# Weights of a feed-forward stage as bf16 copies in device memory, and its chunks in reverse

### Which function is being tuned?

```python
x = x + gate1 * (concatenate([att, h_m]) @ w_out)
hff = rms_norm(x, g_norm2) * (1.0 + scale2) + shift2
gte, up = split(hff @ w_ffn_in, 2)          # w_ffn_in (1024, 2 * 2816)
x = x + gate2 * ((silu(gte) * up) @ w_ffn_out)   # w_ffn_out (2816, 1024)
return rms_norm(x, g_final)
```

### Which lines change?

Both FFN weights are first copied, with conversion, into bf16 tensors in device memory (`wfi_s`, `wfo_s`): twelve copies on GpSimd's queue, one per quarter of steps 12 to 14. Plain loads then bring them to SBUF: `Wfi` on ScalarE's queue, two pieces at the end of the last own step and six during stage B, `Wfo` on SyncE's queue at the start of the FFN. The FFN takes the chunks in the reverse order (0 to 15), so that its first three are the last three of stage B and still lie in `xb_ring`; these three are neither stored nor loaded. VectorE's wait for the final gain goes from the start of the FFN to its first use, and some FFN tiles get other places.

```diff
@@ -212,6 +212,8 @@
     th_s = dscr("th_s", [8, 128, 2, 512], F32)
     at_s = dscr("at_s", [NT, 128, 4, 128], BF16)
     x1_s = dscr("x1_s", [NT, 128, D], F32)
+    wfi_s = dscr("wfi_s", [8, 128, 2 * DFF], BF16)
+    wfo_s = dscr("wfo_s", [128, NFC, D], BF16)
 
     base = (nc.sbuf_base + 31) // 32 * 32
     M = Mem(nc, base, nc.sbuf_usable_end - base)
@@ -397,21 +399,25 @@
     thl_ring.append(M.tile("thl1", [128, 512], F32))
 
     at(wfo_mark)
+    hfT_ring = M.ring("hfT", 2, [128, 8, 256], BF16)
+    assert M.top <= xs_mark
+    at(xs_mark + 3 * 4096)
+    x1_ring = xb_ring[::-1] + [M.tile("x1r", [128, D], F32)]
     Wfo = M.tile("Wfo", [128, NFC, D], BF16)
-    x1_ring = M.ring("x1r", 4, [128, D], F32)
+    gu = M.tile("gu", [128, NFC, 256], BF16)
     xf_ring = M.ring("xf", 2, [128, D], F16)
-    hfT_ring = M.ring("hfT", 2, [128, 8, 256], BF16)
-    gu = M.tile("gu", [128, NFC, 256], BF16)
-    sg_ring = M.ring("sg", 3, [128, 256], F32)
-    sf_ring = M.ring("sf", 4, [128, 4], F32)
-    so_ring = M.ring("so", 2, [128, 4], F32)
+    sg_ring = M.ring("sg", 2, [128, 256], F32)
     assert M.top <= over1_mark
     at(z3_mark)
     tt_ring = M.ring("tt", 2, [128, D], F32)
     oo_t = M.tile("oo", [128, D], F32)
     gfin_t = M.tile("gfin", [128, D], F32)
+    sf_ring = M.ring("sf", 4, [128, 4], F32)
+    so_ring = M.ring("so", 2, [128, 4], F32)
     at(spT_mark)
     g2row = M.tile("g2row", [128, D], F32)
+    sg_ring.append(M.tile("sg2", [128, 256], F32))
+    assert M.top <= phase_mark
     at(z3_mark)
     dg2 = M.tile("dg2", [128, 8, 128], F32)
 
@@ -500,6 +506,7 @@
         s_endB = sem("endB")
 
         s_cB = sem("constsB_loaded")
+        d_wfi = sem("ffn_weights_copied")
         s_dg = sem("diag")
         s_gm = sem("gate_spread")
         s_gr = sem("gate_row")
@@ -1108,6 +1115,9 @@
                     own_gates(key[1] - 12)
                 if key == ("q", 15, 3):
                     finish(79)
+                    act.wait_ge(d_wfi, 16 * 12)
+                    load_wfi(0)
+                    load_wfi(1)
 
             for g in range(8):
                 square(g)
@@ -1140,6 +1150,13 @@
                     act.wait_ge(s_mm["g1"], 1)
                 act.activation(out=qe_t.rearrange("p (a b) d -> p a (b d)", a=2), in_=pairs[ev.slot[key]], func=AF.Exp,
                                bias=lnq).then_inc(s_rd["bq"], 1)
+                if k in (0, 1, 3, 5, 7, 9):
+                    load_wfi(2 + (0, 1, 3, 5, 7, 9).index(k))
+
+            def load_wfi(p):
+                if p == 4:
+                    act.wait_ge(s_endA, 5)
+                act.dma_start(out=Wfi[p], in_=wfi_s[p]).then_inc(s_wfi, 16)
 
             def E(key):
                 k = k_of(key[1])
@@ -1203,7 +1220,10 @@
             act.wait_ge(s_endB, 5)
 
             def fnorm(c):
-                act.wait_ge(s_x1[c % 4], 32 + 16 * (c // 4 + 1))
+                if c < 3:
+                    act.wait_ge(s_rd["op"], NT - c)
+                else:
+                    act.wait_ge(s_x1[c % 4], 32 + 16 * ((c + 1) // 4))
                 if c >= 2:
                     act.wait_ge(s_mm["xt"], 64 + 2 * (c // 2))
                 act.activation(out=xf_ring[c % 2], in_=x1_ring[c % 4], func=AF.Square, accum_out=sf_ring[c % 4][:, 0:1]).then_inc(s_sq, 1)
@@ -1639,10 +1659,11 @@
 
             def final(c):
                 dve.wait_ge(s_ors, 2 * c + 2)
+                if c == 0:
+                    dve.wait_ge(s_const, 64 + 16)
                 dve.scalar_tensor_tensor(out=oo_t, in0=x1_ring[c % 4], scalar=so_ring[c % 2][:, 2:3], in1=gfin_t, op0=ALU.mult,
                                          op1=ALU.mult).then_inc(s_oo, 1)
 
-            dve.wait_ge(s_const, 64 + 16)
             hfT(0)
             for gi in range(NT // 2):
                 for f in range(NFC):
@@ -1763,6 +1784,14 @@
             def k_of(n):
                 return NT - 1 - n
 
+            def k(key):
+                p = 4 * (key[1] - 12) + key[2]
+                if 0 <= p < 8:
+                    pool.dma_start(out=wfi_s[p], in_=w_fi[:, p, :]).then_inc(d_wfi, 16)
+                elif 8 <= p < 12:
+                    f = slice((0, 6, 12, 17)[p - 8], (6, 12, 17, 22)[p - 8])
+                    pool.dma_start(out=wfo_s[:, f, :], in_=w_fo[:, f, :]).then_inc(d_wfi, 16)
+
             def q(key):
                 if key == ("q", 15, 3):
                     pool.wait_ge(s_mm["q"], 16)
@@ -1792,11 +1821,6 @@
                 qv = qTb_ring[g % 2][:, :, (n % 4) * 128:(n % 4) * 128 + 128]
                 pool.tensor_tensor(out=qt_ring[k % 2].rearrange("p (g h) t -> p g h t", g=2), in0=bc(qv.unsqueeze(1), [128, 2, 4, 128]),
                                    in1=qe_t.rearrange("p (g h) t -> p g h t", g=2), op=ALU.mult).then_inc(s_qt, 1)
-                if k in (0, 1, 3, 4, 6, 7, 9, 10):
-                    p = (0, 1, 3, 4, 6, 7, 9, 10).index(k)
-                    if p == 4:
-                        pool.wait_ge(s_endA, 5)
-                    pool.dma_start(out=Wfi[p], in_=w_fi[:, p, :]).then_inc(s_wfi, 16)
 
             def kvb(key):
                 n = key[1]
@@ -1815,7 +1839,7 @@
                 pool.wait_ge(s_ars, 32 + 2 * k + 1)
                 pool.tensor_tensor(out=st[:, 8:12], in0=st[:, 4:8], in1=mhalf[:, 0:4], op=ALU.pow).then_inc(s_ars, 1)
 
-            step = {"v": v, "hx": hx, "sc": sc, "aT": aT, "q": q, "endA": endA, "bq": bq, "kvb": kvb, "rs": rs}
+            step = {"v": v, "hx": hx, "sc": sc, "aT": aT, "k": k, "q": q, "endA": endA, "bq": bq, "kvb": kvb, "rs": rs}
             for key in ev.order:
                 if key[0] in step:
                     step[key[0]](key)
@@ -1844,8 +1868,6 @@
                 pool.wait_ge(s_dr, 2 * c + 2)
                 pool.tensor_tensor(out=x1_ring[c % 4], in0=tt_ring[c % 2], in1=x1_ring[c % 4], op=ALU.add).then_inc(s_x2, 1)
 
-            pool.dma_start(out=Wfo[:, 0:11, :], in_=w_fo[:, 0:11, :]).then_inc(s_wfo, 16)
-            pool.dma_start(out=Wfo[:, 11:22, :], in_=w_fo[:, 11:22, :]).then_inc(s_wfo, 16)
             fnorm(0)
             fnorm(1)
             for gi in range(NT // 2):
@@ -2003,7 +2025,8 @@
                 if k in (3, 7):
                     load_group((k + 5) // 4)
                 sp.wait_ge(s_rd["op"], k + 1)
-                sp.dma_start(out=x1_s[k], in_=xb_ring[q % 3]).then_inc(d_x1[q % 3], 16)
+                if k < 13:
+                    sp.dma_start(out=x1_s[k], in_=xb_ring[q % 3]).then_inc(d_x1[q % 3], 16)
                 if k + 3 < NT:
                     load_chunk(k + 3)
                 if q + 3 < 8 + NT:
@@ -2014,7 +2037,7 @@
                 if key[0] in step:
                     step[key[0]](key)
             for i in range(3):
-                n = len([k for k in range(NT) if (8 + k) % 3 == i])
+                n = len([k for k in range(13) if (8 + k) % 3 == i])
                 sp.wait_ge(d_x1[i], 16 * n)
             sp.sem_inc(s_endB, 1)
             sp.wait_ge(s_endB, 5)
@@ -2022,17 +2045,15 @@
             def load_x1(c):
                 if c >= 4:
                     sp.wait_ge(s_oo, c - 3)
-                sp.dma_start(out=x1_ring[c % 4], in_=x1_s[c]).then_inc(s_x1[c % 4], 16)
-
-            load_x1(0)
-            load_x1(1)
+                sp.dma_start(out=x1_ring[c % 4], in_=x1_s[NT - 1 - c]).then_inc(s_x1[c % 4], 16)
+
+            load_x1(3)
             sp.dma_start(out=gfin_t, in_=gfin_b).then_inc(s_const, 16)
-            load_x1(2)
-            load_x1(3)
+            sp.dma_start(out=Wfo[:, 0:11, :], in_=wfo_s[:, 0:11, :]).then_inc(s_wfo, 16)
+            sp.dma_start(out=Wfo[:, 11:22, :], in_=wfo_s[:, 11:22, :]).then_inc(s_wfo, 16)
             for c in range(NT):
                 sp.wait_ge(s_oo, c + 1)
-                n = NT - 1 - c
-                sp.dma_start(out=out[n * 128:(n + 1) * 128, :], in_=oo_t).then_inc(d_out, 16)
+                sp.dma_start(out=out[c * 128:(c + 1) * 128, :], in_=oo_t).then_inc(d_out, 16)
                 if c + 4 < NT:
                     load_x1(c + 4)
             sp.wait_ge(d_out, 16 + 16 * NT)
```

### What does the profiler show before the change?

The page is one execution under the profiler, slowest core; times in us unless marked ns, Lnnn a source line. Parts: engine busy times, 40 slices in busy tenths (PEclk is TensorE's granted clock), DMA queues, the critical chain, the costliest instruction groups (busy, mean ns, idle before and its releaser), DMA issues.

```text
span 1424.0 us, 26633 instructions; the slowest of 8 cores (1407.8 to 1424.0 us)
## 1 busy us (share of the span) xinstructions
PE 1097.4 (77%) x9280; PEld 815.2 (57%) x9280; DVE 659.4 (46%) x1233; ACT 571.9 (40%) x1145; POOL 538.2 (38%) x469
## 2 busy tenths in 40 slices
PE   0468799889986677763475547359999999999996
PEld 0347678677654454532344435147768678687683
DVE  3447688785655456366454536223223222232221
ACT  1467577675544555454354335212213112122121
POOL 2417677666355344436443324302312123122201
PEclk9979899999999998986588879769999999999998
DMA  9945975332311101115599886580101101011000
GB/s 295 267 157 189 205 217 186 135 119 90 104 45 38 56 33 73 75 40 144 158 197 235 221 198 160 133 166 2 60 1 61 47 14 60 1 61 60 1 31 30
DMA packets 44674, 155.40 MB, mean 109 GB/s; under 512 B 4992, under 2 KB 12800, under 8 KB 41472
## 3 DMA queue, kind: packets, MB, share of 16 engines
q1 hardware_dynamic: 41376, 125.76, 26.9%
q0 software_dynamic: 2592, 23.74, 10.4%
q10 hardware_dynamic: 576, 4.19, 0.9%
HBM read 146.33 MB, written 31.09 MB: 125 GB/s over the span
## 4 chain that ended last, share of the span: by engine, by line
PE 57%; DMA 10%; issue 10%; DVE 9%; ACT 8%; POOL 5%; DVEq 0%; SPq 0%; ACTq 0%; POOLq 0%
PE psum L893 22%; PE psum L915 11%; PE psum L603 7%; DMA cfl<-cf_s 4%; PE psum L583 3%; PE psum L853 3%; PE psum L586 2%; DMA x<-xp 2%; DMA gfin<-gfin_b 2%; DVE cv L1311 2%; POOL PA L1736 2%; PE psum L691 2%; DMA m_t<-m 2%; POOL xs L1711 1%; PE psum L678 1%
## 5 line engine op out<-in xcount | busy, mean ns | idle before, releaser
L893 PE MATMUL psum<-hfT,Wfi 128*128 128x256 bf16 x2816 | 313.4, 274 | 15.1 <-DVE hfT L1636 15.1
L893 PEld LDWEIGHTS psum<-hfT,Wfi 128*128 128x128 bf16 x2816 | 275.9, 98 | 50.1 <-issue 15.9
L1651 DVE TENSOR_TENSOR gu<-psum,sg 128x256 bf16<-128x256 f32 x176 | 73.8, 424 | 210.7 <-ACT sg L1225 208.8
L1736 POOL TENSOR_TENSOR PA<-Ex,EB 128x1024 bf16<-128x1024 f32 x48 | 116.7, 2442 | 126.8 <-ACT Ex L1063 126.7
L1225 ACT ACTIVATE sg<-psum 128x256 f32<-128x256 f32 x176 | 66.5, 383 | 238.7 <-PE psum L893 238.3
L1711 POOL TENSOR_SCALAR xs<-x,st 128x1024 f16<-128x1024 f32 x55 | 156.9, 2852 | 9.7 <-POOL st L1705 9.7
L915 PE MATMUL psum<-Wfo,gu 128*128 128x512 bf16 x704 | 153.3, 379 | 0.0
L603 PE MATMUL psum<-hT,Wk 128*128 128x258 bf16 x1024 | 132.4, 286 | 11.1 <-DVE cv L1314 5.7
L1845 POOL TENSOR_TENSOR x1r<-tt,x1r 128x1024 f32<-128x1024 f32 x16 | 38.5, 2408 | 245.2 <-DVE tt L1674 245.2
L603 PEld LDWEIGHTS psum<-hT,Wk 128*128 128x128 bf16 x1024 | 101.5, 102 | 29.8 <-issue 13.7
L915 PEld LDWEIGHTS psum<-Wfo,gu 128*128 128x128 bf16 x704 | 68.9, 98 | 81.4
(11 more groups left out here) (233 smaller groups left out, 1923.5 us busy)
## 6 DMA issues: line engine op xcount, KB each, us to landing
x<-xp SPq DMA_DIRECT2D x67, 512.0 KB, 4.7
wm<-w_mod SPq DMA_DIRECT2D x32, 512.0 KB, 4.3
Wfi<-w_fi POOLq DMA_DIRECT2D x8, 1408.0 KB, 17.4
xb<-xp SPq DMA_DIRECT2D x16, 512.0 KB, 4.7
x_s<-xb SPq DMA_DIRECT2D x16, 512.0 KB, 4.0
x1r<-x_s SPq DMA_DIRECT2D x16, 512.0 KB, 4.4
out<-oo SPq DMA_DIRECT2D x16, 512.0 KB, 2.9
Wfo<-w_fo POOLq DMA_DIRECT2D x2, 2816.0 KB, 35.3
```

Source lines behind the costliest of these rows:

```text
L893: ins = pe.matmul(banks[m % 4][:, half * 256:(half + 1) * 256], lhsT=Wfi[kc][:, c0:c0 + 128], rhs=hfT_ring[gi % 2][:, kc, :], start=(kc == ...
L1651: dve.tensor_tensor(out=gu[:, f, :], in0=banks[m % 4][:, 256:512], in1=sg_ring[m % 3], op=ALU.mult).then_inc(s_gu, 1)
L1736: pool.tensor_tensor(out=PA_ring[m % 4], in0=Ex_ring[m % 2], in1=EB[:, kb, :, :], op=ALU.mult).then_inc(s_PA, 1)
```

### How fast was the old version?

| what | value |
| --- | --- |
| time, median of 3 runs | 1438.55 us (1433.87 to 1529.04) |
| the profiled execution: time, span of its slowest core | 1425.56 us, 1424.0 us |
| spans of the eight cores | 1407.8 to 1424.0 us |
| busy share of the span | TensorE 77%, VectorE 46%, ScalarE 40%, GpSimd 38% |
| chain that ended last | TensorE 57%, DMA 10%, issue 10%, VectorE 9%, ScalarE 8%, GpSimd 5% |
| `Wfi` load (8 pieces of 1408 KB), median to landing | 17.4 us |
| `Wfo` load (2 pieces of 2816 KB), median to landing | 35.3 us |

### Did it help?

Faster: a run takes 3.2% less time than it did.

The changed kernel takes 1388.28 us (median of 4 runs, 1385.26 to 1398.11), the kernel before 1438.55 us. The ratio is 0.9678, 95% interval [0.9625, 0.9731]: 3.2% faster. In some executions the cores of one die run some per cent slower; such runs (1529.04 us of before is one) count in the medians of this document, but not in its ratios. The profiled execution took 1387.61 us, that of before 1425.56 us.

What follows compares the result with a forecast made beforehand. The prediction took two stretches, the output stage and the feed-forward entry, to be bound by transfers. Its terms, -25 - 18 + 5 = -38 us, gave 1400 us, range 1375 to 1430, with 0.66 on faster by over 2%.

Steps and rivals of the forecast that it cites:

- the output stage 25 us shorter: Output stage, about 700 to 908 us: ten chunks at 13.7 us each could run at 11.2, so some 25 us back.
- the entry of the feed-forward stage 18 us shorter: Feed-forward entry: of the 26.88 us wait on the final gain's load, about 9 stay and 18 come back.
- the core's own steps ahead of the output stage (steps 12 to 15) 5 us longer: Own steps: twelve added converting copies, 17.3 MB, may delay loads of x; 5 us taken.
- The prediction's 72 and 35 us: Output stage: loading the first weight's 11.5 MB costs some 72 us of all engines converting, about 35 us as plain copy.
- 63.7 us on stored states: Output stage: three waits on stored-state loads, 19.16, 19.84 and 24.65 us, together 63.7 us, not all expected back.
- the copies' 108 us of engine time: Own steps: twelve converting copies, 17.3 MB, cost about 108 us of all engines, in slices one to three tenths busy.
- The way to the other side: Copies at under half rate end after last own step, holding output stage up 60 us or more: about 1460; slower 0.09.
- the 160 GB/s of the estimate: Converting queue before the change: 23.74 MB in 148 us of sixteen engines, about 160 GB/s; used to price the copies.

### Why was the prediction right?

The forecast was 1400 us, from 1375 to 1430, and faster by over 2%; measured were 1388.28 us. It added up three terms: the output stage 25 us shorter, the entry of the feed-forward stage 18 us shorter, the core's own steps ahead of the output stage (steps 12 to 15) 5 us longer. Measured, as means of the eight cores, were -35.8, -18.4 and +12.5 us. All three had the right sign; two were mis-sized, and that the sum came close (-38 against -41.7 us) is in part luck, because one error made up for most of the other. Most of the rest of the 12 us between forecast and measurement is not the change's: the forecast started from a median of 1438.55 us, and later runs of the kernel before had medians of 1432.0 and 1431.82 us.

The main cause of the gain is that the first FFN weight is read from half as many bytes while the output stage needs the DMA engines for its own loads. With the copies alone, and the FFN otherwise as before, the kernel took 1400.37 us, 0.9773 of before; with the chunks reversed alone, and both weights loaded from float32 as before, 1414.89 us, 0.9866. The mean output stage fell from 199.2 to 163.4 us with the whole change, to 164.0 us with the copies alone, and did not fall with the reversal alone (200.0 us). With the old queue and the old places of issue but bf16 copies as the source, it took 170.9 us, and with float16 copies that still had to be converted 171.9 us. So it is the bytes and not the conversion: on the slowest cores the eight loads took 68.5 us of all sixteen DMA engines from float32, 34.2 us from bf16 and 33.1 us from float16. The prediction's 72 and 35 us, worked out from the two queues' rates, were close to this. That it is the bytes and not the layout of the float32 tensor is read from equal rates (337, 337 and 348 GB/s read) and from the second weight's loads, and was not tried by itself.

The output stage, forecast 25 us shorter, became 35.8 us shorter. The prediction saw the chain of waits stand 63.7 us on stored states, and sized what would come back by the pace: it took one interval after the last load (847.32 to 858.52 us between two starts of an instruction that comes once a chunk, 11.2 us) as the pace free of the loads, against 13.7 to 13.8 us for the ten chunks before it. One interval was too few. The five from there to the last chunk (847.32 to 895.8 us) are 9.7 us in the mean, which would have made it 41 us; the changed stage ran at 10.3 us a chunk from first to last, loads included. The trace of before had a nearer measure: TensorE itself stood 36.0 us for the loads of the stored states on the slowest core, 33.8 us in the mean of the cores, against 2.4 and 1.7 us in the changed kernel.

It also left the two pieces loaded ahead of the stage without a price of their own. Putting all eight plain loads back to the old places, on the same queue, lengthened the stage from 163.4 to 169.5 us.

The entry of the FFN (from the output stage's last product to the first product with the first weight), forecast 18 us shorter, became 18.4 us shorter (33.9 to 15.5 us). The reason given was half the story. The prediction counted on the last chunk's store and reload being left out and on the wait for the final gain being moved to its first use. The first held: with the copies alone, which keep store and reload, the entry took 22.2 us, and the two stood in its chain with 3.19 and 4.89 us. Moving the wait did not matter, because the gain now lands in time: in the changed kernel it was issued at 892.7 us and landed 6.0 us later, the first cast that waited for it before begins at 902.86 us. With the copies alone the wait stands at its old place, and yet the gain landed in 5.1 to 8.3 us. With the reversal alone, which still loads the second weight by converting transfers, it landed after 6.7 us in place of 26.9 us; the traces put its issue 0.06 us ahead of the big load there and 0.41 us behind it before. A second reload in front of it is not the reason, since with the copies alone both reloads stand there. That the order of issue made the difference is read from these traces and was not tried by itself.

The own steps, forecast 5 us longer, became 12.5 us longer (357.4 to 369.9 us). The prediction set the copies' 108 us of engine time against a stretch with one to three tenths busy, and so priced them by the mean load. The first own step has no attention in it and issues its four copies within 37 us (351.38 to 388.07 us), three of them with a median of 27.2 us to landing; a store of 512 KB then took 31 us (28.5 to 31.5 on the eight cores; none took more than 6.8 us before), ScalarE stood 9.8 us for it, and a load of x held ScalarE 10.6 us just before. With every copy one step later the own steps took 361.4 us, so 8.5 of the 12.5 us were a matter of place. The cause of the remaining 4 us stays open.

The way to the other side, copies too slow to end before the last own step and holding the output stage up, did not come about: in 345 to 500 us of the slowest core eight copies wrote 11.53 MB in 51.6% of sixteen engines' time, 80 us or 144 GB/s, near the 160 GB/s of the estimate. The last copy was issued at 571.6 us, none of its kind took more than 21.7 us to land, and the first load that waits for them was issued at 669.9 us.

### What carries over to other kernels?

Price a converting load by the bytes that it reads: where a weight is read from float32 in a stretch that the DMA engines bound, a narrow copy made in a stretch with idle DMA engines halves the load's cost there, though more bytes are moved in all (169.56 MB against 155.40 MB by the pages). Look then at the shortest step in which the copies are issued, not at the mean load: in such a step loads and stores on SyncE's queue took three to seven times as long to land. What a wait will give back is read more nearly from the time that the waiting engine stood for it (33.8 us here, for 35.8 us gained) than from the chain's pieces (63.7 us) or from one interval after it. A small load that a stage's start waits for is better issued ahead of the large ones; here that rests on the traces of three kernels, not on a run that changed the order alone.

### What did the runs show of the hardware?

Conversion on the way from float16 to bf16 cost nothing that can be measured here: it took 33.1 us of all sixteen engines for 11.53 MB (33.1 to 37.8 on the eight cores), the plain load from bf16 34.2 us (31.4 to 37.0) on the same queue. From float32 it is 68.5 us (67.6 to 71.8) for 23.07 MB read, so on the slowest cores all three read at some 340 GB/s (337, 337 and 348).

A transfer's time to land went with a sub-microsecond order of issue: the gain's 512 KB took 4.1 to 6.7 us to land (eight cores) where it was issued just ahead of a converting load of 2816 KB, 0.06 us on the slowest core, and 20.6 to 26.9 us where it was issued just behind it, 0.41 us on the slowest core. The second also had one more load of 512 KB ahead of it on its own queue; with two such loads ahead of it, but the big load a plain one behind it on the same queue, it took 5.1 to 8.3 us.
